# Reordering loads, squares, gate sums and the last weight splits in a fused attention, pooling and MLP layer

## Chip, cores and metric

The kernel runs as one program on all eight cores of one Trainium2 chip. The metric is device time in microseconds of the slowest core, from the launch to its end. Smaller is better. Times of a kernel are medians over a few runs.

## The reference, cut to what matters

One layer of a streaming encoder is applied to a prompt of 2048 rows and to eight streams of 16 rows, all with the same weights. Everything is fp32.

```python
mod = silu(c) @ w_mod + b_mod
sh1, sc1, g1, sh2, sc2, g2 = split(mod, 6)
h = rms_norm(x) * (1 + sc1) + sh1
proj = h @ w_in                    # 256 pooling, 3 x 768 attention, 12 gate columns
q = rms_norm(q) * q_gain
k = rms_norm(k) * k_gain
logf = log_sigmoid(f_logit + b_f)  # summed over the rows: F
pool_y = pool_mixer(u)             # trailing means over 2, 4, 8, 16 rows
att = softmax(q k^T / 8 + F_q - F_k, causal) @ v
x = x + g1 * (concat(pool_y, att) @ w_out)
h2 = rms_norm(x) * (1 + sc2) + sh2
x = x + g2 * (square(relu(h2 @ w_up)) @ w_down)
```

## The kernel before, in words

Each core has two tiles of 128 prompt rows of its own and one stream of 16 rows. It computes keys and values for all 16 tiles of the prompt and the queries and outputs for its own. A product in fp32 is made of three: each operand is split into a high part (ScalarE copies it into fp32r) and a low part (VectorE subtracts the high part from the raw value), and TensorE multiplies hi with hi, lo with hi and hi with lo. So every matmul's weights pass ScalarE first and VectorE second, in the order in which these engines are told to do so.

The engines run five separate programs that meet in semaphores; nothing reorders them. The stages are these:

- The opening. SP issues the pieces of `LOADS` (L260) in their order into a ring of 11 buffers, `q_raw`; a load waits until the piece 11 places before it is used up. `("sc", k)` and `("sh", k)` are pieces of the modulation weights for scale and shift, `("wq", p)` pieces of the first weights of the input projection, `("x", s)` the prompt's tiles. TensorE makes the scale products (L105), the projection of own tile 0 (L929), the shift products (L105), the projection of own tile 1 (L929), and then sums and mean squares of all 16 tiles in four groups (L952, L958). The squares are made by ScalarE (L587) for tiles 0 to 11 and by POOL (L568) for tiles 12 to 15. ScalarE and VectorE split the own rows (L616, L767) and the weight pieces (L598, L741): both halves of a tile's rows, then two pieces.
- The loop, 58 steps. A step projects one tile to keys and values (L1816, in two halves), normalises the keys (L1703 to L1730), turns them (L1874), and, once the first tiles are there, scores one attention unit (L1744, L1863). The lists `EARLY`, `MODS` and `LATE` (from `stream_items`, L201) say for each step which raw pieces SP loads two steps ahead, and which of them ScalarE (`split`, L1501) and VectorE (L1637 to L1641) split in that step. `OUT_SPLIT_AT` (L198) puts the eight chunks of the output projection's weights, two pieces each, into steps 48, 49, 51, 51, 52, 53, 54 and 55. In steps 1 to 4 VectorE also works through the gates' chain (`mid_dve`, L823: L839 to L847 in step 2, L850 to L854 in step 3, both ahead of the key split at L1730) and the queries' norm of the streams (`q_norm(2)`, in `late_dve` of step 2, behind the key split). TensorE adds the gates' totals to the four small matmuls of L1022.
- The end. The attention rows are merged in three groups (`merge_half`, L1675 to L1688). Groups 0 and 1 are turned by TensorE inside the loop (`turn_mixed`, L1254) into the bank `ps_x`, which the modulation of the residual uses before. The output projection (`project_out`, L1281) accumulates eight row chunks j into eight banks d; chunks 6 and 7 belong to the third merged group, which is turned between them (`end_pe`). `end_act`, `end_dve` and `end_pool` copy these last chunks, and split the first up-weights: ScalarE at L1317, POOL as one instruction at L1345. `end_loads` issues the load of `xT`, the core's own rows of x, once all pieces of `SPLITS` are split. VectorE adds the gated product to it (L136, L137), d by d, and ScalarE squares the result (L1320).
- The channel mixing (L1973 to L2082): the norm, and the MLP with its weights streamed in.

Of the kernel before, what the change touches and what calls it, by code (L numbers as in the profile page):

```python
# [197 lines left out]
OUT_SPLIT_AT = [NT - 3, NT - 2, NT, NT, NT + 1, NT + 2, NT + 3, NT + 4]  # L198


def stream_items():  # L201

    early, late, mod = ([[] for _ in range(STEPS)] for _ in range(3))
# [26 lines left out]
SPLITS = FIRST + [x for i in range(STEPS) for x in EARLY[i] + LATE[i]]  # L230
SPLIT_NO = {x: n for n, x in enumerate(SPLITS)}
RAWS = FIRST + [x for i in range(STEPS) for x in EARLY[i] + MODS[i] + LATE[i]]
# [21 lines left out]
def copies_before(u):  # L254
# [5 lines left out]
LOADS = ([("sc", k) for k in range(KT)] + [("wq", p) for p in range(4)] + [("sh", k) for k in range(KT)]  # L260
         + [("wq", p) for p in range(4, PIECES_W)] + [("x", s) for s in range(2, SLOTS)])
# [22 lines left out]
def mixing(nc, t, keep, O, sems):  # L284
# [5 lines left out]
    with ExitStack() as ctx:  # L290
# [129 lines left out]
                 "scaled x_squared x_scaled g_hi_ready g_ready w_hi_ready w_ready ge_scaled ge_hi_ready ge_ready projected e_projected "  # L420
# [120 lines left out]

        def opening_pool(pool):
# [15 lines left out]
            pool.dma_start(t["shift_f"], ext_f[SHIFT_S:SHIFT_S + 1, :]).then_inc(shift_out0, 16)  # L558
            for c in range(2):
# [34 lines left out]
        def opening_act(act, split_first):  # L594
# [40 lines left out]
            for s in range(8, 12):  # L635
                square(act, s)
# [5 lines left out]
            for n in range(2):  # L642
# [4 lines left out]
                split_first(4 + 2 * n, 6 + 2 * n)  # L647
                if n:
# [66 lines left out]
        def q_norm(dve, n, rows_of, w_of, out, ready):  # L715
            r = slice(0, w_of)
            q = by_head(rows_of[r])
# [3 lines left out]
            dve.tensor_scalar(vq[r], ssq[r], 1.0 / HD, EPS, ALU.mult, ALU.add).then_inc(Q["q_normed"], 1)  # L721
            dve.wait_ge(Q["rooted"], (3, 4, 6)[n])
# [6 lines left out]
        def opening_dve(dve, split_first):  # L729
# [33 lines left out]
            for i in range(2):  # L763
                for half in range(2):
                    dve.wait_ge(Q["g_hi_ready"], 2 * i + half + 1)
                    k = slice(4 * half, 4 * half + 4)
                    dve.tensor_tensor(g_lo[:, i, k, :], x_own[i][:, k, :], g_hi[:, i, k, :].bitcast(F32), ALU.subtract).then_inc(Q["g_ready"], 1)  # L767
                split_w(2 * i)
                split_w(2 * i + 1)
# [49 lines left out]
            for n in range(2):  # L819
                split_first(4 + 2 * n, 6 + 2 * n)  # L820
                q_norm(dve, n, q_rows[n], P, qgain, Q["q_ready"])

        def mid_dve(dve, i):  # L823
# [3 lines left out]
            if i == 1:  # L827
# [8 lines left out]
                dve.scalar_tensor_tensor(fa[:], f[:], -1.0, f[:], ALU.mult, ALU.max).then_inc(Q["f_chain"], 2)  # L836
            if i == 2:
# [17 lines left out]
            if i == 4:  # L855
                dve.wait_ge(Q["cols_summed"], 6)
                dve.tensor_tensor(off4[:], ps_off, last[:, 0:4], ALU.subtract).then_inc(Q["f_chain"], 1)
                dve.wait_ge(Q["f_chain"], 11)
                dve.tensor_tensor(rst[:].rearrange("p (q r) -> p q r", r=P), y0[:].rearrange("p (q r) -> p q r", r=P),
                                  off4[:].unsqueeze(2).broadcast_to([P, 4, P]), ALU.add).then_inc(Q["row_ready"], 1)  # L860

            if i - 1 in at_items:
                n = at_items[i - 1][0]
                dve.wait_ge(Q["qh_ready"], 2 * GROUPS + n + 1)
                dve.tensor_tensor(qx[:, :, 1, :], ps_x[:, 0:XH * P].rearrange("p (h r) -> p h r", r=P), qx[:, :, 0, :].bitcast(F32), ALU.subtract
                                  ).then_inc(Q["ql_ready"], 1)

        def late_dve(dve, i):
# [12 lines left out]
            if i == 2:  # L881
                q_norm(dve, 2, qc, NEW, qg, Q["qs_ready"])
# [27 lines left out]
        def opening_pe(pe):  # L910
# [31 lines left out]
            def sums(q):  # L942
# [11 lines left out]
                for j in range(4):  # L954
                    pe.wait_ge(Q["x_squared"], 4 * q + j + 1)
# [48 lines left out]

        def late_pe(pe, i):
# [8 lines left out]
            if i == 2:  # L1014
# [4 lines left out]
                done.then_inc(Q["cols_summed"], 1)  # L1019
                pe.wait_ge(Q["f_chain"], 8)  # L1020
                for j in range(4):
                    done = pe.matmul(ps_tot[:, 4 * j:4 * j + 4], keep.ident[:, 32 * j:32 * j + HEADS], total4[:], start=True, stop=True)  # L1022
# [205 lines left out]
        def mix_act(act, i):  # L1228
# [5 lines left out]
            for m, at in ((0, NT + 3), (1, NT + 5)):  # L1234
                if i == at:
                    act.wait_ge(E["m_turned"], m + 1)
                    act.activation(m_hi_at(m), both(ps_x), ACT.Copy).then_inc(E["m_hi_ready"], 1)

        def mix_dve(dve, i):
# [5 lines left out]
            for m, at in ((0, NT + 3), (1, NT + 5)):  # L1245
                if i == at:
                    dve.wait_ge(E["m_hi_ready"], m + 3)
                    dve.tensor_tensor(m_lo_at(m), both(ps_x), m_hi_at(m).bitcast(F32), ALU.subtract).then_inc(E["m_ready"], 1)
# [10 lines left out]
        def project_out(pe, tiles, chunks):  # L1259
            for j in chunks:  # L1260
                pe.wait_ge(S["split_ready"], SPLIT_NO["o", j, 1] + 1)
                pe.wait_ge(E["m_ready"], READY_OF_CHUNK[j])
                for d in tiles:
                    if j == 0:
                        if d < 2:
                            pe.wait_ge(S["evicted"], NT)
# [8 lines left out]
                        elif d == 6:  # L1275
                            pe.wait_ge(E["m_ready"], 4)
# [9 lines left out]
        def tail_pe(pe, i):  # L1286
            if i == NT + 2:
                pe.wait_ge(S["biased"], MOD_CHUNKS)
                pe.wait_ge(E["merged"], 2)
                pe.wait_ge(E["m_ready"], 2)  # L1290
                pe.wait_ge(E["taken"], len(TRIPS))
                turn_mixed(pe, 0, (0, 1), ps_x)
            if i == NT + 4:
                pe.wait_ge(E["m_ready"], 3)
                pe.wait_ge(E["merged"], 4)
                turn_mixed(pe, 1, (0, 1), ps_x)
# [13 lines left out]
        def end_act(act):  # L1310
            for half in range(2):
# [10 lines left out]
        def end_dve(dve):  # L1322
            for half in range(2):
# [3 lines left out]
                                  ).then_inc(E["m_ready"], 1)  # L1327
            dve.wait_ge(E["x_in"], 16)
# [48 lines left out]
        def _(sp):  # L1377
# [46 lines left out]
            for i in range(-2, STEPS):  # L1424
                store_x(sp, i)
                if 0 <= i + 2 < STEPS:
# [73 lines left out]
        def _(act):  # L1500
# [128 lines left out]
            end_act(act)  # L1629

        @block.vector
        def _(dve):
# [60 lines left out]
            for i in range(STEPS):  # L1693
# [26 lines left out]
                if n is not None:  # L1720
# [9 lines left out]
                    dve.tensor_tensor(ksplit[:, :, 1, :], kn, ksplit[:, :, 0, :].bitcast(F32), ALU.subtract).then_inc(S["k_lo_ready"], 1)  # L1730
                if i in UNIT_AT:
# [63 lines left out]
            end_dve(dve)  # L1795

        @block.tensor
        def _(pe):
# [79 lines left out]
            for i in range(STEPS):  # L1878
# [16 lines left out]
                if i in TURN_AT:  # L1895
# [6 lines left out]
                    pe.transpose(ps_x[:, 3 * P:3 * P + ROWS_R], rows[:], keep.ident[0:ROWS_R, 0:ROWS_R]).then_inc(S["turned"], 1)  # L1902
                if i < NT:
# [323 lines left out]
```

## Time and profile before

| what | value |
|---|---|
| median of three runs | 899.1 us (896.14 to 899.84) |
| the profiled execution | 895.35 us |
| its span, core 7 | 893.6 us |
| PE busy | 785.7 us, 88% of the span |
| DVE busy | 541.1 us, 61% |
| ACT busy | 406.7 us, 46% |
| POOL busy | 97.4 us, 11% |

The profile is one execution, shown for its slowest core. PE is TensorE's matmuls, PEld its weight loads, DVE is VectorE, ACT ScalarE, POOL GpSimd, and SPq the queue of SyncE that issues loads. A line such as L1816 is a line of the kernel. In a timeline, the time in brackets is how long the engine was idle before the instruction, and the name behind the arrow is what released it. Rows of one kind that follow each other are put together as xcount. A landing is the time from the issue of a transfer to its end.

### The profile page before, as it was taken

The numbers are of one execution on the slowest core, as the hardware profiler recorded it, in microseconds if no ns is written. First come the engines' busy times: TensorE is split into PE (matmuls) and PEld (weight loads), VectorE is DVE, ScalarE is ACT, GpSimd is POOL, SyncE is SP. The second block draws the span as 40 slices with busy tenths as digits, with TensorE's granted clock in tenths as the row PEclk, the third lists the DMA queues.
The fourth block names the chain that finished last, engine by engine and source line by source line (L and its number), as shares of the span: only waits on it lengthen the run. The fifth ranks groups of instructions, "written<-read, shape, count | busy, mean of one in ns | idle before, by whom it ended". The sixth has DMA issues, their size and how long they took to land. (4 is left out here: it accounts for less than half of the span.)

```text
span 893.6 us, 15394 instructions; the slowest of 8 cores (882.3 to 893.6 us)
## 1 busy us (share of the span) xinstructions
PE 785.7 (88%) x5705; PEld 661.7 (74%) x5705; DVE 541.1 (61%) x1277; ACT 406.7 (46%) x910; POOL 97.4 (11%) x124
## 2 busy tenths in 40 slices
PE   2499587899989997999999999997495999999998
PEld 0267455678768876777767787786494999999998
DVE  0431688647586766664756766678855766654442
ACT  0332524436455654454545455466323555543331
POOL 0200522112430002200002000000006000000000
PEclk9999896899989999999999999998578899999999
DMA  8968524455343456688998858775511355535553
GB/s 238 304 191 285 168 71 131 118 167 148 91 124 110 119 145 190 196 169 213 189 223 209 228 149 234 195 198 156 179 67 48 100 183 187 212 114 172 171 179 103
DMA packets 69967, 149.02 MB, mean 167 GB/s; under 512 B 9878, under 2 KB 23879, under 8 KB 67717
## 3 DMA queue, kind: packets, MB, share of 16 engines
q1 hardware_dynamic: 48693, 116.09, 42.1%
q10 hardware_dynamic: 19792, 29.80, 15.1%
q0 software_dynamic: 1408, 2.15, 0.7%
q8 instruction: 46, 0.75, 0.3%
q14 instruction: 28, 0.23, 0.1%
HBM read 137.00 MB, written 11.00 MB: 166 GB/s over the span
## 5 line engine op out<-in xcount | busy, mean ns | idle before, releaser
L1816 PE MATMUL bank<-t_w_hi,t_x_hi 128*128 128x512 f32 x384 | 163.1, 425 | 4.9 <-DVE t_x_lo L1641 3.8
L1816 PE MATMUL bank<-t_w_lo,t_x_hi 128*128 128x512 f32 x384 | 152.9, 398 | 0.0
L1816 PE MATMUL bank<-t_w_hi,t_x_lo 128*128 128x512 f32 x384 | 152.8, 398 | 0.0
L1816 PEld LDWEIGHTS bank<-t_w_hi,t_x_hi 128*128 128x128 f32 x384 | 74.1, 193 | 30.8 <-issue 12.8
L1816 PEld LDWEIGHTS bank<-t_w_hi,t_x_lo 128*128 128x128 f32 x384 | 73.9, 192 | 17.2
L1816 PEld LDWEIGHTS bank<-t_w_lo,t_x_hi 128*128 128x128 f32 x384 | 74.2, 193 | 13.3 <-issue 0.5
L1637 DVE TENSOR_TENSOR t_w_lo<-t_raw,t_w_hi 128x512 fp32r<-128x512 f32 x72 | 51.1, 725 | 49.4 <-ACT t_w_hi L1514 49.2
L2082 PE MATMUL c_ps_d<-c_a_lo,c_dn_hi 128*128 128x272 f32 x256 | 74.3, 290 | 0.0
L2082 PE MATMUL c_ps_d<-c_a_hi,c_dn_lo 128*128 128x272 f32 x256 | 73.8, 288 | 0.0
L2082 PE MATMUL c_ps_d<-c_a_hi,c_dn_hi 128*128 128x272 f32 x256 | 73.7, 288 | 0.0
L2032 DVE TENSOR_TENSOR c_dn_lo<-c_dn_raw,c_dn_hi 128x1024 fp32r<-128x1024 f32 x32 | 39.2, 1225 | 43.7 <-ACT c_dn_hi L1991 43.7
L1592 ACT ACTIVATE t_ksplit<-t_kvn 128x256 fp32r<-128x256 f32 x48 | 20.0, 417 | 96.4 <-DVE t_kvn L1728 96.4
L1609 ACT ACTIVATE t_probs<-t_probs,least 128x128 f32<-128x128 f32 (+2 forms) x84 | 46.2, 551 | 35.9 <-DVE least L1744 34.3
L1863 PE MATMUL bank<-t_v,t_pT 128*128 128x128 f32 x408 | 59.6, 294 | 0.9 <-DVE O L1764 0.9
L1991 ACT ACTIVATE c_dn_hi<-c_dn_raw 128x1024 fp32r<-128x1024 f32 x32 | 33.9, 1060 | 55.8 <-PE c_ps_d L2082 55.8
L1863 PEld LDWEIGHTS bank<-t_v,t_pT 128*128 128x128 f32 x408 | 54.3, 207 | 1.1 <-DVE t_pT L1749 1.0
L1446 POOL TENSOR_TENSOR t_raw<-t_raw,modT 128x512 f32<-128x512 f32 x32 | 36.6, 1164 | 166.2 <-DMA t_raw<-in_xt 166.2
L1554 ACT ACTIVATE t_kT<-bank 128x512 fp32r<-128x512 f32 x48 | 28.5, 594 | 48.2 <-PE bank L1874 28.9
L1703 DVE SCALAR_TENSOR_TENSOR t_kvn<-bank,rstd,t_bias 128x512 f32<-128x512 f32 x48 | 35.8, 746 | 23.4 <-PE bank L1816 19.0
L2082 PEld LDWEIGHTS c_ps_d<-c_a_hi,c_dn_hi 128*128 128x128 f32 x256 | 48.3, 189 | 0.0
L2082 PEld LDWEIGHTS c_ps_d<-c_a_hi,c_dn_lo 128*128 128x128 f32 x256 | 48.2, 188 | 0.0
L2082 PEld LDWEIGHTS c_ps_d<-c_a_lo,c_dn_hi 128*128 128x128 f32 x256 | 48.0, 188 | 0.0
(363 smaller groups left out, 1828.5 us busy)
## 6 DMA issues: line engine op xcount, KB each, us to landing
t_raw<-in_w_kv SPq DMA_DIRECT2D x72, 256.0 KB, 5.1
t_raw<-in_w_mod SPq DMA_DIRECT2D x64, 256.0 KB, 5.2
up_raw<-in_w_up SPq DMA_DIRECT2D x16, 1024.0 KB, 4.8
c_dn_raw<-in_w_down SPq DMA_DIRECT2D x32, 512.0 KB, 4.5
t_brow<-brow ACTq DMA_DIRECT2D x46, 256.0 KB, 6.5
q_raw<-in_w_mod SPq DMA_DIRECT2D x16, 512.0 KB, 16.7
t_raw<-in_xt SPq DMA_DIRECT2D x32, 256.0 KB, 3.5
q_raw<-in_xt SPq DMA_DIRECT2D x14, 512.0 KB, 10.1
```

What stands on the lines that cost most here:

```text
L1446: pool.tensor_tensor(x, x, wide[:, 4 * item[2]:4 * item[2] + 4, :], ALU.mult).then_inc(S["scaled"], 1)
L1554: act.activation(kT[b % 2][:, :, s * P:(s + 1) * P], ps_kt, ACT.Copy).then_inc(S["kT_ready"], 1)
L1592: act.activation(ksplit[:, :, 0, :], by_head(kvn[n % 2][:, 0:GW]), ACT.Copy).then_inc(S["k_hi_ready"], 1)
L1609: act.activation(p, p, ACT.Exp, scale=-1.0, bias=least[:, piece, HG * g + h:HG * g + h + 1], accum_out=total[:, piece, HG * g + h:HG * g + ...
L1637: dve.tensor_tensor(w_at(w_lo, item), raw_of(item)[:], w_at(w_hi, item).bitcast(F32), ALU.subtract).then_inc(S["split_ready"], 1)
L1703: dve.scalar_tensor_tensor(kvn[n % 2][:], ps_kv[(i - 1) % 2][:], keep.rstd[:, 4 * q + s:4 * q + s + 1], bias[:, g, :], ALU.mult, ALU.add). ...
L1816: last = pe.matmul(ps_kv[i % 2][0:m, :], a, c[:, at, :], start=(k == 0 and j == 0), stop=(k == KT - 1 and j == 2))
L1863: last = pe.matmul(ps_o[:, n * P:(n + 1) * P], pT[u % 2][:, part, cols], v[(HG * b + s) % V_RING][:, h, :], start=(s == first and part == ...
L1991: act.activation(dn_hi[s % DB][:], dn_raw[s % DB][:], ACT.Copy).then_inc(S["dn_hi_ready"], 1)
L2032: dve.tensor_tensor(dn_lo[s % DB][:], dn_raw[s % DB][:], dn_hi[s % DB][:].bitcast(F32), ALU.subtract).then_inc(S["dn_ready"], 1)
L2082: last = pe.matmul(ps_d[d % 3][:, 0:ROWS], w[s % DB][:, i, :], x[:, f, :], start=(f == 0 and j == 0), stop=(f == FT - 1 and j == 2))
```

## The change

- In `LOADS` all eight `wq` pieces come ahead of the eight `sh` pieces. TensorE's order is unchanged. ScalarE and VectorE take the pieces 0 and 1 each ahead of one half of own tile 0's rows, pieces 2 and 3 behind them, and own tile 1's rows after that.
- Tiles 11, 12 and 13 are squared by POOL, 14 and 15 by ScalarE. POOL's have a semaphore of their own, `x_squared_pool`.
- The gates' instructions of steps 2 and 3 go from `mid_dve` to a new `after_keys`, which stands behind the key split. The totals go into step 3 on TensorE, between the two halves of the projection. The queries' norm of the streams is divided: sums in step 2, the rest in step 3.
- Merged groups 0 and 1 are turned into `bank[0]` and `bank[1]`, and the waits go with them.
- Chunks 6 and 7 of `OUT_SPLIT_AT` go behind the loop: chunk 6 is split at the start of `end_act` and `end_dve`, chunk 7 behind the first half of the third group.

```diff
-OUT_SPLIT_AT = [NT - 3, NT - 2, NT, NT, NT + 1, NT + 2, NT + 3, NT + 4]
+OUT_SPLIT_AT = [NT - 3, NT - 2, NT, NT, NT + 1, NT + 2, STEPS, STEPS + 1]
...
-LOADS = ([("sc", k) for k in range(KT)] + [("wq", p) for p in range(4)] + [("sh", k) for k in range(KT)]
-         + [("wq", p) for p in range(4, PIECES_W)] + [("x", s) for s in range(2, SLOTS)])
+LOADS = ([("sc", k) for k in range(KT)] + [("wq", p) for p in range(PIECES_W)] + [("sh", k) for k in range(KT)]
+         + [("x", s) for s in range(2, SLOTS)])
...
+        def square_by_pool(pool, s):
+            loaded(pool, "x", s)
+            pool.wait_ge(Q["f_summed"], s // 4)
+            pool.tensor_tensor(sq(s % 4), buffer("x", s)[:], buffer("x", s)[:], ALU.mult).then_inc(Q["x_squared_pool"], 1)
+
...
             pool.dma_start(t["shift_f"], ext_f[SHIFT_S:SHIFT_S + 1, :]).then_inc(shift_out0, 16)
+            square_by_pool(pool, 11)
...
-            for s in range(12, SLOTS):
-                loaded(pool, "x", s)
-                pool.wait_ge(Q["f_summed"], 3)
-                pool.tensor_tensor(sq(s % 4), buffer("x", s)[:], buffer("x", s)[:], ALU.mult).then_inc(Q["x_squared"], 1)
+            square_by_pool(pool, 12)
+            square_by_pool(pool, 13)
...
             for i in range(2):
                 for half in range(2):
+                    if i == 0:
+                        split_w(half)
                     act.wait_ge(Q["x_scaled"], 2 * i + half + 1)
                     k = slice(4 * half, 4 * half + 4)
                     act.activation(g_hi[:, i, k, :], x_own[i][:, k, :], ACT.Copy).then_inc(Q["g_hi_ready"], 1)
-                split_w(2 * i)
-                split_w(2 * i + 1)
+                if i == 0:
+                    split_w(2)
+                    split_w(3)
...
-            for s in range(8, 12):
+            for s in range(8, 11):
                 square(act, s)
...
                 split_first(4 + 2 * n, 6 + 2 * n)
+                if n == 0:
+                    square(act, 14)
+                    square(act, 15)
...
             if i == 2:
+                q_sums(dve, 2, NEW)
+            if i == 3:
                 q_norm(dve, 2, qc, NEW, qg, Q["qs_ready"])
...
-                for j in range(4):
-                    pe.wait_ge(Q["x_squared"], 4 * q + j + 1)
+                pe.wait_ge(Q["x_squared"], (4, 8, 11, 13)[q])
+                if q >= 2:
+                    pe.wait_ge(Q["x_squared_pool"], (1, 3)[q - 2])
...
+        def totals(pe, i):
+            if i == 3:
+                pe.wait_ge(Q["f_chain"], 8)
+                for j in range(4):
+                    done = pe.matmul(ps_tot[:, 4 * j:4 * j + 4], keep.ident[:, 32 * j:32 * j + HEADS], total4[:], start=True, stop=True)
+                done.then_inc(Q["cols_summed"], 1)
...
             if i == NT + 2:
-                pe.wait_ge(S["biased"], MOD_CHUNKS)
+                pe.wait_ge(S["evicted"], NT)
                 pe.wait_ge(E["merged"], 2)
-                pe.wait_ge(E["m_ready"], 2)
-                pe.wait_ge(E["taken"], len(TRIPS))
-                turn_mixed(pe, 0, (0, 1), ps_x)
+                turn_mixed(pe, 0, (0, 1), bank[0])
...
-        def end_act(act):
+        def end_act(act, split):
+            split(LATE[STEPS])
             for half in range(2):
...
                 if half == 0:
                     act.wait_ge(E["up_in"], 32)
                     act.activation(up_hi0[:], up_raw[0][:], ACT.Copy).then_inc(E["up_hi_ready"], 1)
+                    split(LATE[STEPS + 1])
...
-        def end_dve(dve):
+        def end_dve(dve, split):
+            split(LATE[STEPS])
             for half in range(2):
...
+                if half == 0:
+                    split(LATE[STEPS + 1])
             dve.wait_ge(E["x_in"], 16)
...
                     dve.tensor_tensor(ksplit[:, :, 1, :], kn, ksplit[:, :, 0, :].bitcast(F32), ALU.subtract).then_inc(S["k_lo_ready"], 1)
+                after_keys(dve, i)
...
+                totals(pe, i)
                 if i < NT:
                     project(i, 1)
```

## Rows read from the trace of the kernel before

**Rows 1.** Spans of two of the eight cores

```profile
core 6: 883.4 us, clock 0.940
...
core 7: 893.6 us, clock 0.947
```

**Rows 2.** Chain that ended last: start, duration in us, engine and line, count

```profile
694.29 99.01 PE c_ps_u L2069 x765
```

**Rows 3.** Loads: duration, start, landing; stretch: PE, PEld, DVE, ACT, POOL, clock, DMA

```profile
L465 SPq DMA_DIRECT2D q_raw<-in_w_mod x1: 1176/1176/1176, 16.2 to 16.2; - x1
DMA to landing us min/median/max: 23.3/23.3/23.3
...
L467 SPq DMA_DIRECT2D q_raw<-in_w_qu x1: 328/328/328, 42.8 to 42.8; - x1
DMA to landing us min/median/max: 10.8/10.8/10.8
...
40.00:44.00 4.00, 4.00 (x11) 3.12 (x11) 2.75 (x3) 0.00 (x0) 0.00 (x0) 1.00 1.00 319
```

**Rows 4.** Timeline of the opening: start, us, engine, group [idle before <- its releaser]

```profile
38.28 0.77 PE L929 MATMUL bank<-q_w_hi,q_g_hi 128*128 128x512 f32 x1 [6.80 <-DVE q_w_lo L741]
...
43.11 0.63 PE L929 MATMUL bank<-q_w_hi,q_g_lo 128*128 128x512 f32 x1
...
51.91 3.63 PE L105 MATMUL bank<-q_raw,cT 128*2 128x256 f32 x64
...
55.47 0.50 PE L929 MATMUL bank<-q_w_hi,q_g_hi 128*128 128x512 f32 x1
...
68.17 0.30 PE L952 MATMUL bank<-q_x_own,q_wf 128*32 128x128 f32 x1
...
58.52 1.06 ACT L598 ACTIVATE q_w_hi<-q_raw 128x1024 fp32r<-128x1024 f32 x1 [3.83 <-DMA q_raw<-in_w_qu]
```

**Rows 5.** The stretch of the squares, columns as above

```profile
96.00:121.00 25.00, 14.07 (x217) 10.41 (x218) 23.18 (x34) 9.42 (x21) 13.14 (x8) 0.86 0.43 127
```

**Rows 6.** Timeline of the squares' stretch: ScalarE, TensorE, POOL, VectorE

```profile
92.19 3.88 ACT L587 ACTIVATE q_sq<-q_raw 128x1024 f32<-128x1024 f32 x4
...
120.79 0.47 PE L1816 MATMUL bank<-t_w_hi,t_x_hi 128*128 128x512 f32 x1 [3.80 <-DVE t_x_lo L1641]
...
98.35 8.34 POOL L568 TENSOR_TENSOR q_sq<-q_raw 128x1024 f32<-128x1024 f32 x4 [4.30 <-PE bank L958]
...
104.88 1.82 DVE L710 SCALAR_TENSOR_TENSOR ve<-ve,ae 66x1 f32<-66x1 f32 x1
...
117.68 0.17 DVE L710 SCALAR_TENSOR_TENSOR aq<-aq,vq 128x12 f32<-128x12 f32 x1
```

**Rows 7.** The gates' chain: busy times of a stretch, and TensorE's wait

```profile
135.90:138.80 2.90, 0.52 (x3) 0.10 (x1) 2.74 (x7) 0.69 (x3) 0.00 (x0) 1.00 0.28 90
...
143.01 0.49 PE L1874 MATMUL bank<-ident_r,t_ksplit 128*128 128x128 f32 x2 [6.59 <-DVE t_ksplit L1730]
```

**Rows 8.** End of the loop, timeline of TensorE, VectorE, and xT's load

```profile
633.61 1.12 PE L1254 MATMUL bank<-ident,O 128*128 128x128 f32 x4 [6.40 <-DVE modT L122]
...
649.02 1.29 DVE L1639 TENSOR_TENSOR o_lo<-t_raw,o_hi 128x512 fp32r<-128x512 f32 x2 [0.33 <-ACT o_hi L1523]
...
L1360 SPq DMA_DIRECT2D xT<-in_xt_own x1: 328/328/328, 650.3 to 650.3; - x1
DMA to landing us min/median/max: 4.8/4.8/4.8
...
653.87 0.54 PE L1281 MATMUL bank<-m_hi,t_w_hi 128*128 128x272 f32 x1
```

**Rows 9.** Behind the last merge, timeline of ScalarE, POOL, VectorE

```profile
667.82 1.91 ACT L1317 ACTIVATE up_hi<-up_raw 128x2048 fp32r<-128x2048 f32 x1
...
669.81 4.59 POOL L1345 TENSOR_TENSOR up_lo<-up_raw,up_hi 128x2048 fp32r<-128x2048 f32 x1 [176.14 <-ACT up_hi L1317]
...
675.40 0.48 DVE L136 SCALAR_TENSOR_TENSOR x2T<-bank,modT,xT 128x256 f32<-128x256 f32 x1 [4.54 <-PE bank L1281]
```

More of the change, by code:

```diff
@@ L197 @@
 OUT_ORDER = [0, 1] + [2 * g + 2 + half for g in MERGED for half in range(2)]
-OUT_SPLIT_AT = [NT - 3, NT - 2, NT, NT, NT + 1, NT + 2, NT + 3, NT + 4]
+OUT_SPLIT_AT = [NT - 3, NT - 2, NT, NT, NT + 1, NT + 2, STEPS, STEPS + 1]
 def stream_items():
-    early, late, mod = ([[] for _ in range(STEPS)] for _ in range(3))
+    early, late, mod = ([[] for _ in range(STEPS + 2)] for _ in range(3))
     first = [("w", 0, k) for k in range(KT)]
@@ L229 @@
 MERGE_END = [NT + 1, UNIT_AT_END[1] + 1, UNIT_AT_END[2]]
-SPLITS = FIRST + [x for i in range(STEPS) for x in EARLY[i] + LATE[i]]
+SPLITS = FIRST + [x for i in range(STEPS + 2) for x in EARLY[i] + LATE[i]]
 SPLIT_NO = {x: n for n, x in enumerate(SPLITS)}
-RAWS = FIRST + [x for i in range(STEPS) for x in EARLY[i] + MODS[i] + LATE[i]]
+RAWS = FIRST + [x for i in range(STEPS + 2) for x in EARLY[i] + MODS[i] + LATE[i]]
 RAW_NO = {x: n for n, x in enumerate(RAWS)}
@@ L713, in newton, with q_sums @@
             dve.wait_ge(S["newton"], n + 3)
-        def q_norm(dve, n, rows_of, w_of, out, ready):
+        def q_sums(dve, n, w_of):
             r = slice(0, w_of)
-            q = by_head(rows_of[r])
             dve.wait_ge(Q["q_squared"], n + 1)
@@ L721, in q_norm @@
             dve.tensor_scalar(vq[r], ssq[r], 1.0 / HD, EPS, ALU.mult, ALU.add).then_inc(Q["q_normed"], 1)
+        def q_norm(dve, n, rows_of, w_of, out, ready):
+            r = slice(0, w_of)
+            q = by_head(rows_of[r])
             dve.wait_ge(Q["rooted"], (3, 4, 6)[n])
@@ L764, in opening_dve @@
                 for half in range(2):
+                    if i == 0:
+                        split_w(half)
                     dve.wait_ge(Q["g_hi_ready"], 2 * i + half + 1)
@@ L767, in opening_dve @@
                     dve.tensor_tensor(g_lo[:, i, k, :], x_own[i][:, k, :], g_hi[:, i, k, :].bitcast(F32), ALU.subtract).then_inc(Q["g_ready"], 1)
-                split_w(2 * i)
-                split_w(2 * i + 1)
+                if i == 0:
+                    split_w(2)
+                    split_w(3)
             for p in range(4, PIECES_W):
@@ L836, in mid_dve, with after_keys @@
                 dve.scalar_tensor_tensor(fa[:], f[:], -1.0, f[:], ALU.mult, ALU.max).then_inc(Q["f_chain"], 2)
+            if i == 4:
+                dve.wait_ge(Q["cols_summed"], 6)
+                dve.tensor_tensor(off4[:], ps_off, last[:, 0:4], ALU.subtract).then_inc(Q["f_chain"], 1)
+                dve.wait_ge(Q["f_chain"], 11)
+                dve.tensor_tensor(rst[:].rearrange("p (q r) -> p q r", r=P), y0[:].rearrange("p (q r) -> p q r", r=P),
+                                  off4[:].unsqueeze(2).broadcast_to([P, 4, P]), ALU.add).then_inc(Q["row_ready"], 1)
+            if i - 1 in at_items:
+                n = at_items[i - 1][0]
+                dve.wait_ge(Q["qh_ready"], 2 * GROUPS + n + 1)
+                dve.tensor_tensor(qx[:, :, 1, :], ps_x[:, 0:XH * P].rearrange("p (h r) -> p h r", r=P), qx[:, :, 0, :].bitcast(F32), ALU.subtract
+                                  ).then_inc(Q["ql_ready"], 1)
+        def after_keys(dve, i):
             if i == 2:
@@ L1018, in late_pe @@
                     done = pe.transpose(rT[:, q, :], rst[:, (q + 1) * P:(q + 2) * P], keep.ident[:])
[L1019 to L1022, printed above, removed]
                 done.then_inc(Q["cols_summed"], 1)
@@ L1236, in mix_act @@
                     act.wait_ge(E["m_turned"], m + 1)
-                    act.activation(m_hi_at(m), both(ps_x), ACT.Copy).then_inc(E["m_hi_ready"], 1)
+                    act.activation(m_hi_at(m), both(bank[m]), ACT.Copy).then_inc(E["m_hi_ready"], 1)
         def mix_dve(dve, i):
@@ L1247, in mix_dve @@
                     dve.wait_ge(E["m_hi_ready"], m + 3)
-                    dve.tensor_tensor(m_lo_at(m), both(ps_x), m_hi_at(m).bitcast(F32), ALU.subtract).then_inc(E["m_ready"], 1)
+                    dve.tensor_tensor(m_lo_at(m), both(bank[m]), m_hi_at(m).bitcast(F32), ALU.subtract).then_inc(E["m_ready"], 1)
         def turn_mixed(pe, m, halves, bank_of):
@@ L1628, in _ @@
                         act.activation(share[:], gap[:], ACT.Exp).then_inc(S["merge_step"], 1)
-            end_act(act)
+            end_act(act, split)
         @block.vector
@@ L1794, in _ @@
                         merge_half(m, MERGED[m], 1)
-            end_dve(dve)
+            end_dve(dve, split)
         @block.tensor
```

24 lines of the change are left out of this document (7 added, 17 removed).

## The prediction

> **What bounds the kernel now.** I read the views from the outside in. The page's head gives the span of the slowest core and the list of cores the spread: 893.6 us for core 7, against 883.4 us for core 6, and all odd cores lie within 1 us of each other while the even ones end about 8 us sooner [rows 1]. The chain of waits, followed back from the end, is TensorE from 694 us on [rows 2]; nothing the change touches lies after that, so every edit is worth what it does to the moment at which the channel mixing begins. Three places before that moment are touched, and each has its own bound.
>
> In the opening the bound is the queue of loads, then TensorE. The first shift piece lands at 16.2 + 23.3 = 39.5 us, the ten later places of the queue bring the seventh weight piece at 42.8 + 10.8 = 53.6, so one 512 KB piece lands every 1.41 us [rows 3]. TensorE starts the first own projection at 38.28 after 6.80 us of idleness, runs its 48 matmuls, then the 64 shift products from 51.91 to 55.47, then the second projection, 48 matmuls to 68.17 [rows 4]. ScalarE's split of the last weight piece starts only at 58.52, 3.83 us after it could have, when that piece has landed [rows 4].
>
> Between 96 and 121 us VectorE is the bound: 23.18 of 25 us busy, while TensorE has 14.07 [rows 5]. TensorE waits there for squares too, but the wait that ends last is the one for VectorE's split, 3.80 us at 120.79 [rows 6].
>
> At the end of the loop TensorE follows VectorE too: it starts the output projection at 653.87, right behind a unit that VectorE fed [rows 8]. Then TensorE runs to the residual, whose first instruction on VectorE waits 4.54 us for TensorE at 675.40 [rows 9].
>
> **Part by part.** *Loads.* The same bytes are moved before the second projection; only their order changes. From the place at 39.5 us there now come weight pieces 4 to 7 and then the eight shift pieces: twelve pieces, the last at 39.5 + 11 x 1.41 = 55.0 us. Its eight products (3.56 us for 64, so 0.45) end at 55.5, which is when they end now: the first projection starts some 3 us earlier, since the split of the first piece no longer stands behind all of the first slot's row splits, but TensorE then waits for shift pieces. What is gained is behind it. The 48 matmuls of the second projection take 12.70 us today (55.47 to 68.17); at the pace that the first projection reaches (43.11 to 51.91, 38 steps of 0.23 us) they take 11.0, and the missing 1.7 is the wait for the last weight piece, which goes. What is lost: after its idle wait the first projection ran eleven steps at 0.44 us (38.28 to 43.11), which is the pace of the lower of the two clock levels though the granted clock of 40 to 44 us reads 1.00; that costs 11 x 0.21 = 2.3 us [rows 3, 4]. Today the second projection begins without that, because the shift products stand in one block behind dense work. After the change they trickle, 0.45 us in every 1.41, for some 6 us. I take the 2.3, since the only trickling products in the trace, those ahead of 38.28, were followed by it. Part: +0.6. Bounds: -3.5 (no slow stretch, and the last piece 1.8 us early, at a pace of 1.25 us) and +4.7 (24 slow steps instead of 11 for 5.0, less 1.7, and one queue place, 1.4, later).
>
> *Squares.* Slot 11 leaves ScalarE: one of four in 3.88 us, so what waits for the last of them on TensorE, and the weight splits behind them on ScalarE, come 1.0 us sooner (0 to -1.0). POOL takes slot 11 earlier, between its copies into the shift row and the bias rows; its five queued DMAs slip by up to 2.1 us, a quarter of 8.34, but nothing reads those rows before the steps of the loop. Slots 14 and 15 leave POOL for ScalarE: 1.9 us on an engine that is busy 9.42 of these 25 us, cost 0 [rows 5]. POOL's block shrinks from 8.34 us to half, and that frees VectorE: its 66x1 instruction at 104.88 took 1.82 us and ended with POOL's last square (98.35 + 8.34 = 106.69), where the same operation elsewhere takes 0.17 us [rows 6]. I take -1.1 of that 1.65, as POOL may take up its next work sooner; bounds -0.5 and -1.8, the latter all of the idle time left to VectorE in 96 to 121.
>
> *Gates.* Five instructions, 2.74 us of VectorE [rows 7], go from ahead of the key split of step 2 to behind it, three small ones likewise in step 3. TensorE waits for that split, 6.59 us at 143.01. But VectorE is the bound here and does the same work; what went ahead now stands ahead of the next step's instructions. Splitting the extra norm removes only its wait for ScalarE's root, 0.4 us. Totals on TensorE are four tiny matmuls behind a wait that VectorE reaches in step 2: 0. Part: -0.4 (0 to -2.8).
>
> *Merged rows in free banks.* The first turn waits 6.40 us today, until 633.61, for a bank that the modulation of the residual still holds; it can now go earlier. But its split stands at the same place in the order of VectorE, which feeds TensorE here, so 0 (to -1.1, the four turns' own time) [rows 8].
>
> *Last splits.* Taken out of steps 54 and 55: two o_lo splits of 1.29 us, each with a wait of 0.33 us. The first is squarely in the chain of VectorE; beside the second runs ScalarE's copy for the next split. I count one of the two, -1.6 for the output projection's start (0 to -3.2). They come back at the end. Chunk 6's are covered: VectorE has done its last merge and waits for TensorE's turn. Chunk 7's high parts stand behind the up-weights' copy on ScalarE (667.82 + 1.91 = 669.73), so its first low part can start at about 670.3. POOL's up_lo has begun at 669.81 and lasts 4.59 us to 674.40 [rows 9]. As at 104.88, a VectorE instruction that reads two SBUF tiles then waits for POOL's end. So: o_lo is done at 674.40 + 1.29 = 675.7, the last m_lo behind it some 0.4 later, and TensorE's last chunk, which must have begun somewhat ahead of 675.40 today, over a microsecond late. Worse, the load of xT waits for the count of all splits. It is issued at 650.35 today, right behind the split at 649.02, and takes 4.8 us [rows 8]; it will be issued at 675.7 and land at 680.5, where its reader starts at 675.40 today. +5.1, in the old frame; with the -1.6, **+3.5**. If the split is not held up, it ends at 671.6, xT lands at 676.4, and the part is +1.0 - 1.6 = -0.6. Nearest row for the lock: 104.88, so I take +3.5; bounds -0.6 and +3.8 (a landing 0.3 slower).
>
> The Trainium skill ("SBUF — State Buffer", section on the two separate sides) states the same as an exclusive lock: of a VectorE instruction with two SBUF inputs and a POOL instruction, the one that starts first holds the shared port to its end. By that rule the part comes to what I took; without it, to -0.6.
>
> **Sum.** Ahead of the loop: 0.6 - 1.0 - 1.1 - 0.4 = -1.9. The loop passes only a part on: odd and even cores differ by some 10 us at its end [rows 1] however their openings went, so they wait in it for something of its own. I pass on 0.7, an estimate between none and all: -1.3. With +3.5 at the end: +2.2. The profiled execution took 895.35 us (1.75 around its span), so 897.5; it stands 3.75 below the median of 899.1. On the median: 901.3, say **901**.
>
> **Rivals.** *Faster*: the loads come at the quick pace, no slow stretch follows, and o_lo isn't held up. -3.5 - 1.0 - 1.65 - 0.4, all passed on, and -0.6: 892 on the median. For it: the wait for the last weight piece, 3.83 us at 58.52, is one for an issue that came late, so the queue has room. Against it: 104.88.
> *Slower than a measurement can miss*: the slow stretch after the trickling products covers 24 matmuls and more. It decides once about 20 of the 48 run at 0.44, as then the opening gives nothing back and the end's +3.5 stands by itself. With the bound of +4.7: (4.7 - 2.5) x 0.7 + 3.5 = +5.0, 904.
> The Trainium skill ("TensorE: Matmul & The Clock Gate", section on oscillation) says that small groups of matmuls between waits for DMA throttle the clock again. By that rule the slow stretch comes for certain, as at 38.28; it is the +0.6 above and not the -1.7 without it.
> *The change does not do what it says in the opening*: the shift pieces merely take the place of weights, the loop swallows the rest, and xT is late or not: between 899.1 - 1.9 = 897 (not late) and 899.1 + 3.5 = 902.6 (late). Both are within what can't be told apart.
>
> **Numbers.** About 0.5%, 4.5 us, can be told from no change: 894.6 and 903.6 are the limits. Forecast (xT late, opening slightly faster) 0.5; opening empty 0.1; faster rival and what lies near it 0.17; slower rival 0.23. The forecast's upper edge (a slow opening, 24 steps, all passed on) adds to the slower side. Range: from 894.3 to 906.5, the lower one reaching a third into the faster rival, the upper one the slower rival with everything passed on. Faster 0.18, same 0.55, slower 0.27.
>
> **What would show it.** Right: the shift products in groups of eight and their end near 55.5 us; the first matmuls of the second projection at 0.44 us; POOL with two squares where it had four, and the 66x1 instruction at 0.2 us; the start of the output projection 2 to 4 us sooner; an o_lo split of some 4 us that ends with POOL's up_lo; and x2T's first instruction waiting for xT's DMA. Wrong: an o_lo split of 0.65 us beside up_lo, a first x2T that still waits for TensorE, or a second projection at 0.229 us from its first matmul. What breaks the forecast altogether is a start of the output projection that moved by more than 5 us either way.

## The result, and the profile after

The changed kernel took 911.3 us (median of four) against 898.7 us: a ratio of 1.0131, 95% interval 1.0091 to 1.017. Measured again later (e12) the ratio was 1.0084, 1.0053 to 1.0116. It is slower by about 1%, some 8 to 12 us, where 901 was forecast, in a range of 894.3 to 906.5. Medians count every run, while ratios and the means over cores given below leave out executions in which one die ran at a lower granted clock and took longer.

The list of cores of the profiled execution, against [rows 1]:

```profile
core 2: 893.1 us, clock 0.939
...
core 4: 904.8 us, clock 0.934
...
core 7: 903.6 us, clock 0.934
```

The fastest core is now where the slowest was. The lead of the even cores [rows 1] was a chance of that one execution: in 91 others of the kernel before, the odd cores ended, on the mean, anywhere from 9 us sooner to 10 us later than the even ones, and each of the eight cores was the last one several times. So a single core says little, and I cut every core's trace at the same instructions and took means over the eight, in us. The cuts are the first matmul of the second own projection, of the sums, of tiles 0, 3 and 4, of the output projection and of the MLP, and for tile 47 the last of its matmuls of hi with hi. Tiles are the prompt's; the step of the streams' rows lies between tiles 3 and 4.

| stage | before | changed | e12, again | forecast for the part |
|---|---|---|---|---|
| start of the second own projection | 52.1 | 56.0 | 56.7 | |
| start of the sums | 64.1 | 68.9 | 69.3 | loads +0.6 |
| sums to tile 0 | 53.6 | 50.2 | 50.0 | squares -2.1 |
| tile 0 to 3 | 38.4 | 36.4 | 36.2 | gates -0.4, |
| tile 3 to 4 | 26.3 | 30.6 | 30.8 | both rows |
| tile 4 to the end of 47 | 421.7 | 424.5 | 421.0 | |
| end of 47 to output projection | 45.4 | 43.7 | 43.9 | -1.6 |
| output projection to MLP | 38.9 | 44.0 | 44.1 | +5.1 |

The last two lines came as worked out, and the squares gave 3.4 to 3.6 us instead of 2.1. The opening lost 5 us instead of 0.6. Tiles 0 to 3 gained 2 us and the stretch from 3 to 4 lost over 4, where 0.4 was to be gained. From tile 4 to the end of 47, where the change edits nothing, the two profiles differ from before by +2.8 and -0.7, so that stretch scatters by a few us.

**Opening.** Timeline of core 7, TensorE, after; it answers to [rows 4].

```profile
31.11 0.80 PE L950 MATMUL bank<-q_w_hi,q_g_hi 128*128 128x512 f32 x1 [4.18 <-DVE q_g_lo L782]
...
51.33 1.03 PE L105 MATMUL bank<-q_raw,cT 128*2 128x256 f32 x8 [1.70 <-DMA q_raw<-in_w_mod]
...
53.81 1.03 PE L105 MATMUL bank<-q_raw,cT 128*2 128x256 f32 x8 [0.22 <-DMA q_raw<-in_w_mod]
54.77 0.80 PE L950 MATMUL bank<-q_w_hi,q_g_hi 128*128 128x512 f32 x1
55.37 0.63 PE L950 MATMUL bank<-q_w_lo,q_g_hi 128*128 128x512 f32 x1
...
57.50 0.46 PE L950 MATMUL bank<-q_w_hi,q_g_hi 128*128 128x512 f32 x1
```

In the kernel, both projections cover both own tiles: the one ahead of the shift products takes the first 512 columns of the weights, the second one the other 512, from the weight pieces 4 to 7. On this core it went as foreseen: the shift products come mostly in eights behind their DMA, the second projection starts at 54.77 (55.5 was worked out, 55.47 before), and six of its matmuls go at 0.43 us (2 to 11 on the eight cores). The busy times of a stretch of the same core (PE, PEld, DVE, ACT, POOL, then granted clock, DMA share, GB/s):

```profile
51.00:57.50 6.50, 5.76 (x30) 2.48 (x31) 0.85 (x2) 2.37 (x4) 0.00 (x0) 0.50 0.77 243
```

The granted clock is 0.50, the lower level of 1.2 GHz, behind single groups of products; before, the same stretch was densely busy and had 1.00. But core 7 was an exception before. Its first weight piece had landed at 32.1 us, those of the seven others at 25.4 to 28.9, so its first projection ended at 52.0 and theirs at 46.5 to 48.6. On every core the shift products then ran in one block without a wait, as here on core 6 before:

```profile
46.39 3.63 PE L105 MATMUL bank<-q_raw,cT 128*2 128x256 f32 x64
49.96 0.50 PE L929 MATMUL bank<-q_w_hi,q_g_hi 128*128 128x512 f32 x1
```

The second projection began at 50.0 to 53.1 us on the seven others, and at 55.5 on core 7. After, the last shift piece lands four places later in the queue, at 53.5 to 56.9 us, where it was 45.4 to 49.9; the products wait for it, and the second projection behind them begins at 54.5 to 57.9 on all eight. The others lose 2.5 to 7.9 us.

**Squares.** Core 7, POOL, VectorE and TensorE, against [rows 6]:

```profile
96.61 4.19 POOL L545 TENSOR_TENSOR q_sq<-q_raw 128x1024 f32<-128x1024 f32 x2 [2.16 <-PE bank L980]
...
103.02 0.15 DVE L720 SCALAR_TENSOR_TENSOR ve<-ve,ae 66x1 f32<-66x1 f32 x1
...
117.13 0.47 PE L1845 MATMUL bank<-t_w_hi,t_x_hi 128*128 128x512 f32 x1 [2.18 <-DVE t_x_lo L1669]
```

POOL is done at 100.8, the small instruction takes 0.15 us where it took 1.82, and the first tile comes 3.66 us sooner on this core, 0.7 of it because the sums began sooner.

**Tiles 3 to 4.** Core 3, timeline of TensorE after, then the same two rows before, then the stretch's busy times and clock, after and before:

```profile
161.87 0.54 PE L1903 MATMUL bank<-ident_r,t_ksplit 128*128 128x128 f32 x4 [1.97 <-DVE t_ksplit L1758]
163.94 0.49 PE L1066 MATMUL bank<-q_band_a,O 128*64 128x128 f32 x2 [1.54 <-DVE O L892]
```

```profile
161.74 0.54 PE L1874 MATMUL bank<-ident_r,t_ksplit 128*128 128x128 f32 x4 [0.68 <-DVE t_ksplit L1730]
163.82 0.41 PE L1041 MATMUL bank<-q_band_a,O 128*64 128x128 f32 x2 [1.54 <-DVE O L873]
```

```profile
154.20:185.10 30.90, 27.39 (x113) 17.78 (x109) 13.27 (x38) 9.81 (x26) 2.96 (x6) 0.72 0.44 113
```

```profile
155.30:183.60 28.30, 26.09 (x117) 17.05 (x110) 12.52 (x37) 9.39 (x25) 2.98 (x6) 0.76 0.48 127
```

TensorE reaches tile 3 sooner (154.2, not 155.3, on this core), but step 4's key split comes when it came before: what was gained is waited for, 1.97 us instead of 0.68. The wait of 1.54 behind it, for the queries' last split, is the same as before. The small pooling products (L1066, L1041 before) follow, and the granted clock of the stretch is lower. Over all cores TensorE waits 3.7 us in this stretch instead of 1.8, and the clock was low for 10.3 us of it before and for 16.2 after; at half speed these 5.9 us would cost some 3 us, an estimate.

**End.** Core 4, ScalarE, POOL, VectorE, SP and TensorE, against [rows 8, 9], and then xT's issue and landing:

```profile
675.42 1.14 ACT L1551 ACTIVATE o_hi<-t_raw 128x512 fp32r<-128x512 f32 x2
...
675.60 4.61 POOL L1373 TENSOR_TENSOR up_lo<-up_raw,up_hi 128x2048 fp32r<-128x2048 f32 x1 [177.96 <-ACT up_hi L1341]
...
676.07 5.28 DVE L1667 TENSOR_TENSOR o_lo<-t_raw,o_hi 128x512 fp32r<-128x512 f32 x2 [1.89 <-ACT o_hi L1551]
...
681.83 0.37 PE L1307 MATMUL bank<-m_hi,o_hi 128*128 128x272 f32 x1 [1.14 <-DVE m_lo L1352]
...
686.65 0.48 DVE L136 SCALAR_TENSOR_TENSOR x2T<-bank,modT,xT 128x256 f32<-128x256 f32 x1 [4.97 <-DMA xT<-in_xt_own]
```

```profile
L1388 SPq DMA_DIRECT2D xT<-in_xt_own x1: 328/328/328, 681.4 to 681.4; - x1
...
DMA to landing us min/median/max: 5.3/5.3/5.3
```

POOL began 0.47 us ahead of o_lo. The two low parts took 5.28 us instead of 1.29 and ended at 681.35, 1.14 us behind POOL's end at 680.21: the first of them ran to POOL's end, the second behind it. xT is issued right behind, at 681.4, and the residual waits 4.97 us for it. The Trainium skill ("SBUF — State Buffer", section on the two separate sides) states an exclusive lock between a VectorE instruction with two SBUF inputs and a POOL instruction that reads SBUF; the trace agrees, with 4.0 us lost.

### The profile page after: what moved, and what is told of

Read it like the earlier page. It is cut to its first block and busy times, and to the rows that moved or that the text cites. A ratio compares the mean times of both kernels' runs of the same rounds, so it can differ in the third digit from the quotient of the medians.

```text
span 904.8 us, 15387 instructions; the slowest of 8 cores (893.1 to 904.8 us)
## 1 busy us (share of the span) xinstructions
PE 792.3 (88%) x5705; PEld 662.1 (73%) x5705; DVE 545.2 (60%) x1277; ACT 407.3 (45%) x911; POOL 95.3 (11%) x123
## 5 line engine op out<-in xcount | busy, mean ns | idle before, releaser
L1665 DVE TENSOR_TENSOR t_w_lo<-t_raw,t_w_hi 128x512 fp32r<-128x512 f32 x72 | 53.0, 751 | 48.4 <-ACT t_w_hi L1542 48.2
L1731 DVE SCALAR_TENSOR_TENSOR t_kvn<-bank,rstd,t_bias 128x512 f32<-128x512 f32 x48 | 35.8, 745 | 32.1 <-PE bank L1845 27.9
L1474 POOL TENSOR_TENSOR t_raw<-t_raw,modT 128x512 f32<-128x512 f32 x32 | 36.2, 1152 | 172.0 <-DMA t_raw<-in_xt 171.9
```

What stands on the lines that cost most here:

```text
L1474: pool.tensor_tensor(x, x, wide[:, 4 * item[2]:4 * item[2] + 4, :], ALU.mult).then_inc(S["scaled"], 1)
L1665: dve.tensor_tensor(w_at(w_lo, item), raw_of(item)[:], w_at(w_hi, item).bitcast(F32), ALU.subtract).then_inc(S["split_ready"], 1)
L1731: dve.scalar_tensor_tensor(kvn[n % 2][:], ps_kv[(i - 1) % 2][:], keep.rstd[:, 4 * q + s:4 * q + s + 1], bias[:, g, :], ALU.mult, ALU.add). ...
```

## The experiments

First each part alone, put into the kernel before. The theory was that each costs what its stage showed; the rival, that the loop damps it.

**e1, the loads and first splits alone** (`LOADS` and `split_w` as in the change).

> The kernel before with the order of the loads and of the weight splits alone. Theory A (the opening costs): the shift products trickle and end at 55 to 58 us, the second projection starts there, the sums begin 4 to 6 us later than before on the cores that had their shift pieces early and 3 on the others; the whole is 3 to 6 us slower. Theory B (the opening is damped away by the loop, the cost sits elsewhere): the sums begin late too, but the channel mixing starts within 1.5 us of before.

Ratio 1.0048 (1.0025 to 1.007), +4.3 us. The sums begin at 67.9 on the mean, 3.8 later. Core 6, which before began the second projection at 49.96:

```profile
53.40 1.03 PE L105 MATMUL bank<-q_raw,cT 128*2 128x256 f32 x8 [0.69 <-DMA q_raw<-in_w_mod]
...
56.80 0.80 PE L935 MATMUL bank<-q_w_hi,q_g_hi 128*128 128x512 f32 x1
```

Theory A holds: the second projection begins 6.8 us later on this core (3.2 on the mean of the eight), and of the 3.8 us at the sums no part is seen to be lost on the way to the end (+4.3).

**e2, the last splits alone.**

> The kernel before with the last two chunks' splits behind the loop alone. Theory A (late xT): the output projection starts 1.5 to 2 us sooner, the first residual waits for xT's DMA, the stretch from the last output matmul to the MLP is 4 us longer, 3 to 4 us slower in all. Theory B (the tail is not what costs): within 1.5 us of before.

Ratio 1.0049 (1.0019 to 1.0078), +4.4 us. The output projection comes 1.5 us sooner after the end of tile 47, the MLP 5.3 later after that. Theory A.

**e3, the gates' chain and the divided norm alone.**

> The kernel before with the gates' chain and the extra norm behind the key splits alone. Theory A (given back with interest): tile 3 is reached 2 us sooner, tile 4 not sooner, since TensorE waits then and its granted clock falls longer; 0 to 3 us slower. Theory B (the change's loss there is the shifted opening's): tile 4 is reached 1 to 2 us sooner than before, 0 to 2 us faster.

Ratio 1.0056 (1.0019 to 1.0093), +5.0 us. Tiles 0 to 3 took 36.4 us, 3 to 4 took 31.1, with 17.1 us of low clock on every core. Theory A in kind, with more than its 3 us, though the interval (1.7 to 8.3 us) reaches below them.

**e4, the squares alone.**

> The kernel before with the squares divided alone. Theory A: from the sums to the first tile 3 us are saved, as in the changed kernel, and 1 to 3 us are left at the end. Theory B (the loop sets the pace): the first tile comes 3 us sooner, the end does not move by more than 1 us.

Ratio 0.999 (0.9964 to 1.0016). Sums to tile 0 took 50.6 us, 3.0 less, and the mean core ended 4 us sooner, but the time is that of the slowest of eight, whose spans spread by 5 us (standard deviation). As far as the time can tell, theory B; the mean over the cores, in the table below, speaks for a part of the gain.

The four add up to 4.3 + 4.4 + 5.0 - 0.9 = 12.8 us, against 11.8 and 7.6 measured of the whole. The merged rows' banks were not tried alone, so a cost or gain of theirs is not shown.

Next, which half of a part.

**e5, the chain moved, the norm whole.** Against e3, so without the other parts of the change:

```diff
             if i == 2:
                 q_sums(dve, 2, NEW)
-            if i == 3:
                 q_norm(dve, 2, qc, NEW, qg, Q["qs_ready"])
```

> The gates' chain behind the key splits as in the changed kernel, but the extra norm whole in step 2, as before. Theory A (it is the 2.5 us of the norm, now in step 3, that stand ahead of step 4's key split and stretch the low clock over the pooling products): TensorE's wait for that split shrinks from 2 us to under 0.8, the low clock between tile 3 and tile 4 is about 10 us as before and not 17, within 2 us of before. Theory B (the chain itself costs): still 3 to 5 us slower.

0.9993 (0.9934 to 1.0051): an interval too wide to tell. The stretch is as theory A has it: TensorE waits at most 0.7 us for step 4's key split, and the clock is low for 10.7 us from tile 3 to 4. Tiles 0 to 4 took 65.5 us (64.7 before, 67.5 in e3).

**e6, the norm divided, the chain where it was.**

> The extra norm divided between steps 2 and 3, the gates' chain where it was. Theory A: 2 to 5 us slower, with 17 us of low clock between tiles 3 and 4 on most cores. Theory B: within 1.5 us of before.

0.9982 (0.9935 to 1.003). The stretch has the signature of e3 (36.3 and 31.0 us, 18.3 us of low clock), the time does not show it.

**e9 and e10, e3 and e5 again, with more rounds.**

> The gates' chain and the divided norm alone, again, beside the next one on the same chip. Theory A (the divided norm with the moved chain stretches the low clock in front of tile 4): 3 to 5 us slower than before. Theory B (the loss was the chance of that chip's runs): within 1.5 us of before.

> The chain moved, the norm whole in step 2, again. Theory A: within 1.5 us of before, and 3 us or more faster than the one with the divided norm. Theory B: the same as that one.

e9: 1.0044 (1.0021 to 1.0067); e10: 1.0034 (1.001 to 1.0057), so theory A falls for e10: the moved chain costs without the divided norm. Step 2 on core 3, before and then in e10:

```profile
139.54 0.75 PE L1874 MATMUL bank<-ident_r,t_ksplit 128*128 128x128 f32 x4 [6.29 <-DVE t_ksplit L1730]
140.24 0.87 PE L1000 MATMUL bank<-ident,O 128*128 128x128 f32 x3
```

```profile
133.77 0.75 PE L1885 MATMUL bank<-ident_r,t_ksplit 128*128 128x128 f32 x4 [3.42 <-DVE t_ksplit L1740]
137.50 0.87 PE L1007 MATMUL bank<-ident,O 128*128 128x128 f32 x3 [2.98 <-DVE O L879]
...
150.54 0.52 PE L1007 MATMUL bank<-ident,O 128*128 128x128 f32 x3 [0.99 <-DVE O L879]
...
159.01 0.54 PE L1885 MATMUL bank<-ident_r,t_ksplit 128*128 128x128 f32 x4 [0.68 <-DVE t_ksplit L1740]
```

Here it is the query split that comes late: the chain stands between the key split and the queries' (L879), and TensorE, which turns keys and then queries, now waits at the second: 3.42 and 2.98 us, where it waited 6.29 at once. The wait is moved by one instruction, not removed. Step 3 has the same in small (150.54), and step 4's wait for the key split (159.01) is the 0.68 of before.

**e13, e6 again.**

> The extra norm divided, alone, again with more rounds. Theory A (its remainder in step 3 delays step 4's key split, and the low clock then covers the pooling products on every core): tile 3 to tile 4 takes 31 us with 16 to 18 us of low clock, and the kernel is 2 to 4 us slower than before. Theory B (the moved chain is what costs, the norm's division only shifts where TensorE waits): the same stretch, but within 1.5 us of before.

1.0021 (0.9987 to 1.0055), with 36.0 and 30.7 us in the two stretches and 17.1 us of low clock. The time lies between the theories; the mean over the cores (below) is for A. With e6 it shows which edit makes the stretch, by the change against before in us:

| edit | tile 0 to 3 | tile 3 to 4 |
|---|---|---|
| norm divided alone (e6, e13) | -2.1, -2.4 | +4.7, +4.4 |
| chain moved alone (e5, e10) | 0.0, 0.0 | +0.8, +1.6 |
| both (e3, e9) | -2.0, -2.3 | +4.8, +4.5 |

The gain ahead of tile 3 and the loss behind it both come with the norm's division.

**e7, the last splits with chunk 7's high part first.** Against e2:

```diff
                 if half == 0:
+                    split(LATE[STEPS + 1])
                     act.wait_ge(E["up_in"], 32)
                     act.activation(up_hi0[:], up_raw[0][:], ACT.Copy).then_inc(E["up_hi_ready"], 1)
-                    split(LATE[STEPS + 1])
```

> The last two chunks' splits behind the loop, but on ScalarE chunk 7's high part ahead of the up-weights' copy, so that VectorE has its low part done before POOL's long subtraction begins. Theory A (POOL holds VectorE up, and with it xT): the low part takes 1.3 us in two, xT is issued 5 to 6 us sooner than with the splits alone, the first residual waits for TensorE again; 1 to 2 us faster than before. Theory B (xT is late because it is loaded so late, whatever holds the split up): the first residual still waits 1 us or more for xT, 0 to 2 us slower than before.

Median 899.5 of four runs against 902.3, without an interval, so the time tells nothing. Core 1, ScalarE, POOL, VectorE:

```profile
665.71 1.14 ACT L1528 ACTIVATE o_hi<-t_raw 128x512 fp32r<-128x512 f32 x2
...
668.73 4.58 POOL L1350 TENSOR_TENSOR up_lo<-up_raw,up_hi 128x2048 fp32r<-128x2048 f32 x1 [177.01 <-ACT up_hi L1319]
...
666.37 1.29 DVE L1644 TENSOR_TENSOR o_lo<-t_raw,o_hi 128x512 fp32r<-128x512 f32 x2
...
673.30 0.48 DVE L136 SCALAR_TENSOR_TENSOR x2T<-bank,modT,xT 128x256 f32<-128x256 f32 x1 [3.92 <-PE bank L1281]
```

o_lo is done at 667.66, ahead of POOL, and x2T waits for TensorE again. From the end of tile 47 to the MLP it takes 82.3 us: 84.4 before, 88.1 in e2. One line's place is worth 5.8 us. Theory A for the waits.

**e14, e7 again.**

> The last splits behind the loop with chunk 7's high part ahead of the up-weights' copy, again with more rounds. Theory A: 1 to 3 us faster than before, 5 to 6 us faster than with the splits placed as in the change. Theory B (the end gives nothing back, as the output projection only starts sooner by chance): within 1 us of before.

0.9991 (0.9954 to 1.0028); the stretch was 83.1 us. Gone is the loss; the gain of 1.3 us is too small for the time to tell, but shows in the mean over the cores (below).

**e8, old order of the loads, new order of the first splits.**

> The loads in the order of before, the first splits in the order of the change. Theory A (the order of the loads costs, since the shift products wait for their pieces): the sums begin within 1.5 us of before, no low clock ahead of the second projection; within 1.5 us of before or up to 2 faster. Theory B (the order of the splits costs): sums 3 us late, 3 to 5 us slower.

1.0014 (0.9961 to 1.0067). Sums at 62.0 on the mean, 2.1 sooner than before and 5.9 sooner than e1. Core 6, to be read against e1:

```profile
44.66 3.64 PE L105 MATMUL bank<-q_raw,cT 128*2 128x256 f32 x64
48.22 0.50 PE L935 MATMUL bank<-q_w_hi,q_g_hi 128*128 128x512 f32 x1
```

All 64 products in one block, no slow stretch: that is theory A. The loads' new order is what costs. The splits' new order brings the sums forward; a gain at the end is not shown.

**e11 and e16, the changed kernel mended in three places** (the loads of e8, the norm of e5, the end of e7), and **e15**, which also has the gates' chain where it was.

> The changed kernel with three places mended: loads in the old order, the norm whole in step 2, chunk 7's high part ahead of the up-weights' copy. Theory A (these three are all of the loss): 12 us or more faster than the changed kernel, and 1 to 4 us faster than before, by the squares (1) and the end (2). Theory B (the parts cost together what none shows alone, as the scattering of the cores in the loop): still 3 us or more slower than before.

> Old order of the loads with the new order of the splits, squares divided, merged rows in free banks, last splits ahead of the up-weights' copy, and the gates' chain and the norm where they were. Theory A (the gates' part costs 3 us or more in every company): 4 to 7 us faster than before, and 3 us faster than the next one. Theory B (it costs only where TensorE comes to it early): the same as the next one within 1.5 us.

> The same with the gates' chain moved and the norm whole, again, for comparison on this chip: 1 to 3 us faster than before by theory A, 4 us or more faster by theory B.

e11: 0.9981 (0.9953 to 1.001), and e12 below ran beside it: three edits take back about 9 us (1.0084 less 0.9981), less than the 12 of theory A (on the mean over the cores, below, it is 12.0). e16: 0.996 (0.9922 to 0.9998). e15: 0.9924 (0.9894 to 0.9954), 6.8 us less than before, faster than both kernels. Its slowest and fastest cores:

```profile
core 0: 889.1 us, clock 0.937
...
core 4: 875.9 us, clock 0.951
```

e15 is 0.36% below e16 beside it; their intervals overlap, but on the mean over the cores it is 3.1 us below, with twice the standard error at 1.8. Tiles 0 to 4 took 63.0 us in e15 and 66.5 in e16: the moved chain costs in this company too.

**e12, the changed kernel again.**

> The changed kernel again, on this chip. Theory A (the sum of the parts, 4.3 + 4.4 + 5.0 - 0.9): 10 to 14 us slower than before, and the stretch from tile 24 to tile 32, 3 us longer on the mean in the first profile, is no longer than before in this one, as no part of the change has it alone. Theory B (the cores, in step, hold each other up in the loop): that stretch is again 2 us or more longer.

1.0084 (1.0053 to 1.0116), 7.6 us. Theory A's 10 to 14 us are more than that, and the interval (4.8 to 10.4 us) just reaches them. Tiles 24 to 32 took 77.9 us (77.0 before, 80.0 in the first profile): what made the stretch longer in the first profile was chance, as theory A has it.

**The mean over the cores.** The slowest of eight scatters more than their mean. The same runs, read by the mean of the eight spans, give this against the kernel before beside them, in us, with twice the standard error over the executions:

| run | mean over the cores |
|---|---|
| e1, loads and first splits | +4.5 ± 1.5 |
| e2, last splits | +3.8 ± 1.1 |
| e3 and e9, chain and divided norm | +4.2 ± 2.0, +3.4 ± 0.9 |
| e10, chain alone | +1.9 ± 1.1 |
| e13, divided norm alone | +2.6 ± 1.0 |
| e4, squares | -1.8 ± 1.5 |
| e14, last splits mended | -2.0 ± 1.1 |
| e12, the whole change | +8.8 ± 1.4 |
| e11 and e16, three places mended | -3.2 ± 1.2, -3.2 ± 1.6 |
| e15, and the gates as before | -6.3 ± 1.2 |

In e5, e6 and e8 the error is over 2 us and nothing is told.

## Why the prediction was wrong, step by step

- **Loads, +0.6.** The step that failed most: "Its eight products [...] end at 55.5, which is when they end now". Queue places, landing, trickle and slow stretch came much as worked out, on the core that they were worked out for, and with that the end at 54.8. But "now" held for core 7 alone, and there by chance: in that one execution its first pieces landed 3 to 7 us behind those of the others. On the seven others the products ended at 50.0 to 52.2, so the trickle, which cost core 7 nothing, cost them 2.5 to 7.9 us. Measured: +4.3 us (e1), where the bound of +4.7 was made of something else, 24 slow matmuls. The slow stretch was six matmuls on core 7 instead of eleven, 1.3 us instead of 2.3. The granted clock of 1.00 that the prediction set against it, for 40 to 44 us, says nothing of the first eleven matmuls: the trace's first record of the clock on that core begins at 43.7, and a stretch without a record is printed as 1.00.
- **Squares, -2.1.** Right in kind and too small: -3.0 to -3.6 to the first tile, outside the bounds of -0.5 to -2.8. At the end -0.9 in the time, not told from none, and -1.8 ± 1.5 on the mean core.
- **Gates, -0.4 (0 to -2.8).** The second step that failed. The bounds held no loss, and there was one of 4 to 5 us (e3, e9). "VectorE is the bound here and does the same work" was right of the work, but it was taken for "so TensorE ends at the same time". TensorE waits elsewhere instead: for the queries' split behind the chain in step 2 (e10). And "splitting the extra norm removes only its wait" left out that the norm's remainder, 2.4 us of VectorE, then stands ahead of the key split of step 4: TensorE waits 2 us longer there, ahead of small products, and its clock is low for longer. Each half costs by itself, 1.9 ± 1.1 us for the chain (e10) and 2.6 ± 1.0 for the norm (e13) on the mean core; together (e9, 3.4 ± 0.9) they are not told apart from their sum.
- **Last splits, +3.5.** Right in each link: POOL holds o_lo up, xT is issued behind it, the residual waits for xT. Measured +4.4 (e2).
- **Banks, 0.** Not tried alone.
- **Passing on 0.7 of the opening.** It was argued from the odd and even cores, whose difference was chance. Wrong for a loss: e1's 3.8 us at the sums were 4.3 at the end. Of e4's gain of 3.0 at the first tile, 0.9 was left in the time and 1.8 on the mean core; whether a part of it is lost in the loop is not shown.
- **The slower rival** was priced at 904 by a slow stretch of 24 matmuls. Slower it was, but by cores that were not looked at and by a part that was costed as a gain. The upper edge of 906.5, "the slower rival with everything passed on", does not come out of its terms: 899.1 + 2.2 + 3.5 = 904.8.

## What to carry to other kernels

Cost a change on every core, not on the one that was last: where eight cores lie within a few per cent, the slowest of the next execution is another, even of the same kernel. For the same reason, the mean of the cores tells small effects apart that the slowest core hides. Work moved behind an instruction that somebody waits for stands ahead of the next one that somebody waits for; look for the next wait before counting a gain. A low-part split that is to run beside a long POOL instruction over SBUF belongs ahead of it, and a load that waits for "all splits" inherits the last one's place.

## What the runs showed of the hardware

TensorE's granted clock fell where its groups came singly: with groups of 0.6 us (1.0 at the lower level) behind waits of 0.2 to 1.7 us, it was 0.50 in 51 to 57.5 us on core 7, where dense work had 1.00 before, and the work behind it ran at 0.43 us a matmul for six. The Trainium skill ("TensorE: Matmul & The Clock Gate", section on oscillation) tells this of groups of matmuls that are shorter than the waits for DMA between them; the trace agrees in kind, though most waits here were no longer than the groups. Not expected was its weight in the loop: of the stretch from tile 3 to 4, 10.3 us were at the low level before on the mean, and 17.1 in e3 on every core, with 2 us more of waiting in it.
